# x^T loaded and split as it lands, V of four heads by chunks in eight banks, bias rows stored twice, pooling sums on VectorE

## The diff under test

x^T is made on the host and loaded in eight chunks of 128 channels by 1024 tokens. As each lands, ScalarE and VectorE multiply it by the norm's weight and split it; no block of x is turned on TensorE any more. 1/rms is applied afterwards: to V, q and the gates for each token as a scale of the eviction, to K by a multiply with a row of all tokens' scales that a matmul with ones spreads over the partitions (R). x is also loaded by blocks, for the sums of squares only. V of heads 0 to 3 is made at once, channel chunk by channel chunk, 512 wide, in all eight PSUM banks. The pooling sums move from GpSimd to VectorE; small constants come in one packed transfer. The bias is stored twice for each head, in a plain and a "past" variant. Slots for raw weights go from 10 to 9 beside a few new ones that are used later.

```diff
@@ the order of the steps
-    norm.0 x.0 norm.1 V.0.0 x.1 norm.2 norm.3 lin.q.0 x.2 norm.4 V.0.1 x.3 norm.5 V.0.2 x.4 norm.6 V.0.3 x.5
-    lin.q.1 V.0.4 norm.7 x.6 d.0 V.0.5 lin.q.2 x.7 bias V.0.6 lin.u.0 d.1 V.0.7 K.0.0 lin.u.1 d.2 K.0.1 lin.u.2
-    d.3 lin.q.3 lin.gp.0 lin.u.3 tp.q.0 tp.q.1 lin.gp.1 tp.z.0 lin.gp.2 tp.z.1 lin.map.0 lin.map.1 lambda
-    lin.map.2 lin.map.3
+    h.0 h.1 h.2 h.3 h.4 h.5 h.6 h.7 norm.0 norm.1 norm.2 norm.3 norm.4 norm.5 norm.6 norm.7 rstd
+    VX.0 VX.1 VX.2 VX.3 VX.4 VX.5 VX.6 VX.7 V.0.0 V.0.1 V.0.2 V.0.3 V.0.4 V.0.5 V.0.6 V.0.7 R bias
+    K.0.0 lin.gp.0 win K.0.1 lin.gp.1 d.0 lin.gp.2 lin.u.0 d.1 lin.gp.3 lin.u.1 d.2 lin.q.0 lin.u.2 d.3 lin.q.1 lin.q.2
+    lin.u.3 tp.z.0 lin.q.3 tp.z.1 tp.q.0 lin.map.0 lin.map.1 lambda tp.q.1 lin.map.2 lin.map.3
...
+    S.0 exp.0.1 exp.0.0 tp.map.0 K.1.0 diff.0 tp.map.1 K.1.1 PT.0 lin.ga.0 AV.0 lin.ga.1
+    S.1 exp.1.1 K.2.0 exp.1.0 lin.ga.2 diff.1 K.2.1 PT.1 lin.ga.3 AV.1 V.2.0 
+    S.2 exp.2.1 K.3.0 exp.2.0 gates V.2.1 diff.2 K.3.1 PT.2 V.2.2 AV.2 V.2.3
...
@@ ScalarE
+                if kind == "h":
+                    k = item[1]
...
+                    act.wait_ge(chunk_in[k], 16)
+                    act.activation(h_hi[:, k], x_raw[:, k], ACT.Copy, scale=g_col[:, k:k + 1]).then_inc(h_hi_ready, 1)
+                if kind == "rstd":
+                    act.wait_ge(x_ssq, TB)
+                    act.activation(std[:, :], ssq[:, :], ACT.Sqrt, scale=1.0 / D, bias=eps_col[:, 0:1]).then_inc(x_std, 1)
...
@@ VectorE
+                if kind == "h":
+                    k = item[1]
+                    dve.wait_ge(h_hi_ready, k + 1)
+                    dve.scalar_tensor_tensor(h_lo[:, k], x_raw[:, k], g_col[:, k:k + 1], f32(h_hi[:, k]), ALU.mult, ALU.subtract)\
+                        .then_inc(h_lo_ready, 1)
...
+                if kind == "win":
+
+                    step(dve.tensor_tensor(u_pad[:, :, PAD:], f32(h_hi[:, :, 0:P]), f32(h_lo[:, :, 0:P]), ALU.add))
+                    step(dve.tensor_tensor(u_pad[:, :, 0:PAD], f32(h_hi[:, :, 2 * P - PAD:2 * P]), f32(h_lo[:, :, 2 * P - PAD:2 * P]), ALU.add))
+                    step(dve.tensor_tensor(u_pad[:, :, PAD:], u_pad[:, :, PAD:], spread(scale_bc[:, 0:P], P), ALU.mult))
...
+                    double_window(0)
...
+                    dve.scalar_tensor_tensor(v_tok[:, item[2], heads, 1], v_bank(item), std[:, item[2]:item[2] + 1],
+                                             f32(v_tok[:, item[2], heads, 0]), ALU.mult, ALU.subtract).then_inc(lin_free["dve"], 1)
                 elif kind == "K":
                     c = cols(item[2], HALF)
-                    dve.wait_ge(kv_hi, kv)
-                    dve.tensor_tensor(k_t[:, 1, c], ps, f32(k_t[:, 0, c]), ALU.subtract).then_inc(lin_free["dve"], 1)
+                    dve.wait_ge(lin_full, LIN[item] + 1)
+                    dve.tensor_tensor(k_raw[:, c], ps, scale_bc[:, c], ALU.mult).then_inc(lin_free["dve"], 1)
@@ GpSimd
-            pool.dma_start(bias_rows.ap(), bias_sb.rearrange("h (a n) -> h a n", a=1).to_broadcast([HEADS, P, REL + 1]))\
-                .then_inc(bias_stored, 16)
...
+            pool.dma_start(bias_rows[0], twice(bias_sb)).then_inc(bias_stored, 16)
+            pool.dma_start(bias_rows[1], twice(bias_past)).then_inc(bias_stored, 16)
+            pool.wait_ge(bias_stored, 32)
@@ TensorE
+                if kind == "VX":
+
+                    k = item[1]
+                    pe.wait_ge(h_lo_ready, k + 1)
+                    wait_unit(units[0])
+                    for t in range(TB):
+                        for x, w in PASSES:
+                            ins = pe.matmul(lin_bank(("V", 0, t)), h_t[x][:, k, cols(t, P)], unit(units[0], w)[:, cols(k % 2, HALF)],
+                                            start=(k, x, w) == (0, 0, 1), stop=(k, x) == (KC - 1, 1))
```

More of the change, by code:

```diff
@@ L234, in number @@
             last = last and not ahead
-            if kind == "down" or not last:
+            if item == ("VX", KC - 1):
+                DONE[u] = ("lin_full", TB)
+            elif kind in ("down", "VX") or not last:
                 mids += 1
@@ L297, in build @@
         with ExitStack() as first:
-            h_t = sb("h_t", [P, TB, 2, KC, P], F32R, scope=first)
+            h_hi = sb("h_hi", [P, KC, S], F32R, scope=first)
+            with ExitStack() as raw:
+                x_raw = sb("x_raw", [P, KC, S], scope=raw)
+            h_lo = sb("h_lo", [P, KC, S], F32R, scope=first)
+        h_t = [h_hi, h_lo]
         late = ctx.enter_context(ExitStack())
@@ L318, in build @@
         with ExitStack() as first:
-            k_t = sb("k_t", [P, 2, S], F32R, scope=first)
+            k_hi = sb("k_hi", [P, S], F32R, scope=first)
+            with ExitStack() as raw:
+                k_raw = sb("k_raw", [P, S], scope=raw)
+            k_lo = sb("k_lo", [P, S], F32R, scope=first)
+        k_t = [k_hi, k_lo]
         w_hi_key = sb("w_hi_key", [P, KEY_HI, UNIT], F32R)
-        v_tok = sb("v_tok", [P, TB, 2, 2, P], F32R)
+        v_tok = sb("v_tok", [P, TB, 4, 2, P], F32R)
         with ExitStack() as first:
@@ L336, in build @@
         with ExitStack() as first:
-            early = sb("early", [P, 4, KC, PAD + P], scope=first)
+            early = sb("early", [P, 3, KC, PAD + P], scope=first)
         with ExitStack() as first:
@@ L353, in build @@
         bias = sb("bias", [P, S + 2 * P])
-        sub_bc = sb("sub_bc", [P, P])
-        inv_cnt = sb("inv_cnt", [P, GROUPS, P])
-        ident = sb("ident", [P, P])
+        pack = sb("pack", [P, PACKED])
+        g_col = sb("g_col", [P, KC])
+        with ExitStack() as first:
+            scale_bc = sb("scale_bc", [P, S], scope=first)
+        w_lo_scale = sb("w_lo_scale", [P, 1, UNIT], F32R)
         o_part = sb("o_part", [P, P])
         o_junk = sb("o_junk", [P, P])
-        past = sb("past", [P, 2])
+        q_scale = sb("q_scale", [P, 1])
         eps_col = sb("eps_col", [P, 2])
@@ L415, in build @@
         eps_set = sem("eps_set")
-        x_in = [sem(f"x_in{i}") for i in range(4)]
+        ones_set = sem("ones_set")
+        chunk_in = [sem(f"chunk_in{i}") for i in range(KC)]
+        h_hi_ready = sem("h_hi_ready")
+        h_lo_ready = sem("h_lo_ready")
+        x_in = [sem(f"x_in{i}") for i in range(len(x_tok))]
+        diag_ready = sem("diag_ready")
+        scale_full = sem("scale_full")
+        scale_copied = sem("scale_copied")
+        k_ready = sem("k_ready")
         w_landed = [sem(f"w_landed{i}") for i in range(len(raw_slots))]
@@ L505, in raw_unit, with v_heads, v_bank @@
             return raw_slots[RAW[u][0]]
+        def v_heads(item):
+            return slice(0, 4) if item[1] == 0 else slice(item[1] % 2 * 2, item[1] % 2 * 2 + 2)
+        def v_bank(item):
+            heads = v_heads(item)
+            width = heads.stop - heads.start
+            return lin_bank(item)[:, 0:width * P].rearrange("p (h n) -> p h n", h=width)
         def turned(w, part, k):
             return {"u": d_t, "map": z_t, "pp": map_t, "pa": o_t, "out": m_t, "up": h2_t}[w][:, part, k] \
-                if w in ("u", "map", "pp", "pa", "out", "up") else h_t[:, 0, part, k]
+                if w in ("u", "map", "pp", "pa", "out", "up") else h_t[part][:, k, 0:P]
         def round_to(item, part):
@@ L542, in load_x @@
             def load_x(t):
-                if t >= 4:
-                    sp.wait_ge(tp_full, TURN[("x", t - 4)] + 2)
-                sp.dma_start(x_tok[t % 4], x_blocks[t]).then_inc(x_in[t % 4], 16)
+                slot = t % len(x_tok)
+                if t >= len(x_tok):
+                    sp.wait_ge(x_ssq, t - len(x_tok) + 1)
+                sp.dma_start(x_tok[slot], x_blocks[t]).then_inc(x_in[slot], 16)
             for u in range(N_UNITS):
+                for k in range(KC):
+                    if CHUNK_AHEAD[k] == u:
+                        sp.dma_start(x_raw[:, k], x_chunks[k]).then_inc(chunk_in[k], 16)
                 for t in range(TB):
@@ L562, in _ @@
         def _(pool):
-            pool.dma_start(past[:, :], has_past.to_broadcast([P, 2])).then_inc(consts_in, 16)
-            pool.dma_start(inv_cnt.rearrange("p g n -> p (g n)"), inv_count.to_broadcast([P, GROUPS * P])).then_inc(consts_in, 16)
+            pool.memset(ones[:, :], 1.0).then_inc(ones_set, 1)
             pool.dma_start(table, rel_bias_table).then_inc(table_in, 16)
             pool.dma_start(select, bias_select).then_inc(table_in, 16)
-            for m in range(4):
-                pool.dma_start(lam_in[:, m], lambdas[m].to_broadcast([P, HD])).then_inc(lambdas_in, 16)
-            pool.dma_start(sub_bc[:, :], g_sub.to_broadcast([P, P])).then_inc(consts_in, 16)
             def load_near(h):
@@ L576, in load_near @@
                     pool.wait_ge(biased, 4 * (h - 1))
[L577 to L583, removed]
@@ new lines, in load_near, with twice @@
+                pool.dma_start(near[0:CHUNK, 0:CHUNK], shifted(0, 2 * P - 1, CHUNK, CHUNK)).then_inc(near_in[h % 2], 16)
```

(66 more changed lines are left out.)

287 lines of the change are left out of this document (151 added, 136 removed).

## The program it belongs to

```python
h = rms_norm(x, ln_mix_g)                       # x: 1024 tokens x 1024, float32
q, k, v, u, gate_logits = split(h @ w_in)       # w_in: 1024 x 6144
s = q @ k.T * HD**-0.5 + rel_bias               # 8 heads x 2 maps, visible chunks only
o = (softmax(s1) - lam * softmax(s2)) @ v       # per head, then rms_norm(o) * 0.2
z = windowed mean of u (2, 4, 8, 16) - u        # causal, 4 channel groups
y_pool = (z @ w_pool_grp) * pool_scale @ w_proj_pool
x = x + (sig(g_attn) * (o @ w_proj_attn) + sig(g_pool) * y_pool) @ w_out
x = x + relu(rms_norm(x) @ w_mlp_up)**2 @ w_mlp_down
return rms_norm(x)
```

## Baseline

| what | value |
|---|---|
| time, median of 3 runs | 502.06 us (502.03 to 503.62) |
| profiled execution, span of the slowest core (5) | 505.5 us |
| busy: PE / DVE / ACT / POOL | 440.7 / 339.5 / 251.0 / 129.4 us |
| PE busy of 0 to 140 us | 95.2 us |
| PE busy of 140 to 340 us | 199.0 us |
| PE busy of 340 to 505 us | 146.6 us |
| largest group: w_lo on DVE (L769) | 79 of 128x1024, 115.3 us |
| bias_rows stored (L626) | 1536 KB, 35.0 us to landing |
| moved by DMA | 83.72 MB |

### Profiler output for the unedited kernel

The page is one execution under the profiler, slowest core; times in us unless marked ns, Lnnn a source line. Parts: engine busy times, 40 slices in busy tenths (PEclk is TensorE's granted clock), DMA queues, the critical chain, the costliest instruction groups (busy, mean ns, idle before and its releaser), DMA issues.

```text
span 505.5 us, 6742 instructions; the slowest of 8 cores (489.1 to 505.5 us)
## 1 busy us (share of the span) xinstructions
PE 440.7 (87%) x2666; PEld 395.8 (78%) x2666; DVE 339.5 (67%) x373; ACT 251.0 (50%) x375; POOL 129.4 (26%) x93
## 2 busy tenths in 40 slices
PE   1377988947699999999999999997789898999995
PEld 1377877947678889998799998997778786888884
DVE  1399997425888685472664437578587699788842
ACT  2377552425736456342252343553555675776741
POOL 4059574002110201010100100005011393347530
PEclk9989898976899999999999999999789887888887
DMA  8867245779816144031160312646979996997001
GB/s 175 231 225 287 86 131 168 133 150 275 273 56 209 55 165 133 5 89 33 27 207 1 95 55 70 210 167 190 324 256 339 304 321 212 305 343 276 1 0 41
DMA packets 23838, 83.72 MB, mean 166 GB/s; under 512 B 3272, under 2 KB 3400, under 8 KB 23808
## 3 DMA queue, kind: packets, MB, share of 16 engines
q1 hardware_dynamic: 21600, 77.67, 46.3%
q0 software_dynamic: 2208, 5.63, 7.0%
HBM read 81.18 MB, written 2.10 MB: 165 GB/s over the span
## 4 chain that ended last, share of the span: by engine, by line
PE 61%; DVE 19%; DMA 11%; ACT 5%; issue 2%; SPq 0%; ACTq 0%; DVEq 0%
PE lin_ps L1004 15%; PE lin_ps L993 14%; PE s_ps L1107 10%; PE lin_ps L1030 8%; DVE w_lo L769 8%; DMA w_raw<-in_weights 7%; DMA x_two<-in_x 4%; PE s_ps L1091 2%; PE lin_ps L1091 2%; PE s_ps L1052 2%; ACT w_hi L659 2%; PE tp_ps L927 2%; PE s_ps L1078 2%; DVE h_t L791 1%; DVE w_lo_map L769 1%
## 5 line engine op out<-in xcount | busy, mean ns | idle before, releaser
L769 DVE TENSOR_TENSOR w_lo<-w_raw,w_hi 128x1024 fp32r<-128x1024 f32 x79 | 115.3, 1472 | 45.6 <-ACT w_hi L659 45.2
L659 ACT ACTIVATE w_hi<-w_raw 128x1024 fp32r<-128x1024 f32 x88 | 92.1, 1055 | 56.8 <-DMA w_raw<-in_weights 31.7
L993 PE MATMUL lin_ps<-w_hi,h_t 128*128 128x256 f32 x512 | 96.4, 290 | 0.0
L993 PE MATMUL lin_ps<-w_lo,h_t 128*128 128x256 f32 x256 | 76.1, 297 | 12.8 <-DVE w_lo L769 5.8
L993 PEld LDWEIGHTS lin_ps<-w_hi,h_t 128*128 128x128 f32 x512 | 83.2, 200 | 0.0
L1004 PE MATMUL lin_ps<-h_t,w_hi 128*128 128x512 f32 x256 | 80.0, 393 | 0.0
L993 PEld LDWEIGHTS lin_ps<-w_lo,h_t 128*128 128x128 f32 x256 | 51.1, 199 | 15.9 <-DVE w_lo L769 8.3
L1004 PEld LDWEIGHTS lin_ps<-h_t,w_hi 128*128 128x128 f32 x256 | 47.2, 188 | 11.1 <-issue 1.4
L1004 PE MATMUL lin_ps<-h_t,w_lo 128*128 128x512 f32 x128 | 49.9, 390 | 0.0
L579 POOL DMA_DIRECT2D bias<-bias_rows x16 | 8.9, 556 | 121.9 <-DVE s_ps L845 66.6
L1030 PE MATMUL lin_ps<-w_hi,h_t 128*128 128x256 f32 x192 | 38.8, 302 | 0.0
(11 more groups left out here) (254 smaller groups left out, 962.7 us busy)
## 6 DMA issues: line engine op xcount, KB each, us to landing
w_raw<-in_weights SPq DMA_DIRECT2D x96, 512.0 KB, 5.6
w_raw_map<-in_weights SPq DMA_DIRECT2D x13, 512.0 KB, 6.3
w_raw_end<-in_weights SPq DMA_DIRECT2D x8, 512.0 KB, 5.1
w_raw_own<-in_weights SPq DMA_DIRECT2D x6, 512.0 KB, 7.2
x_two<-in_x SPq DMA_DIRECT2D x4, 512.0 KB, 11.5
bias_rows<-bias POOLq DMA_DIRECT2D x1, 1536.0 KB, 35.0
probs<-in_weights SPq DMA_DIRECT2D x3, 512.0 KB, 7.5
w_raw_pt<-in_weights SPq DMA_DIRECT2D x3, 512.0 KB, 6.5
```

The lines of the kernel that those rows point to most:

```text
L659: act.activation(unit(u, 0), raw_unit(u), ACT.Copy).then_inc(w_hi_ready, 1)
L769: dve.tensor_tensor(unit(u, 1), raw_unit(u), f32(unit(u, 0)), ALU.subtract).then_inc(w_lo_ready, 1)
L993: ins = pe.matmul(lin_bank(item)[:, 0:COLS], h_t[:, t, x, k], unit(units[k // 4], w)[:, cols(k % 4)], start=(k, x, w) == (0, 0, 1), stop=( ...
```

## Expected

Data and VectorE were taken to bound the kernel up to the first scores at 139.1 us, TensorE from there to 340; 10 us at the start plus 26 in attention, less 8, gave about 28 us: 474 us, range 462 to 488.

## On the chip

Slower: a run takes 1.1% more time than it did.

The changed kernel took 508.97 us (median of 4 runs, 506.8 to 512.33) against 502.84 us for the kernel before: 1.0111 times as long, with a 95% interval of 1.0069 to 1.0153. It is slower by about 6 us, where 474 us was forecast.

A forecast was written before the change was run, and what follows sets the result against it.

The forecast's parts named there:

- First scores at about 129 us: Start of the kernel: the first score matmul comes at about 129 us, where it came at 139.1 before.
- 97 of work: TensorE before first scores: 43.5 us V, 11 K, 35 twelve groups of q, u and gp, 6 map, 2 turns.
- 6 of half clock: Start, before the first scores: about 6 us put down to TensorE running at half clock.
- 8 of held banks: Start, before first scores: about 8 us while norms, rstd and the V evictions keep the banks.
- 6 of waits for data: Start, before the first scores: some 6 us of waits for data.
- the gain of 10 us: Start of the kernel: the 10 us it was to save, added to 26 us in attention.
- The rival on the slower side: VectorE's added work delays first scores to about 150 us, each head's chain sets attention; 506 us; slower given 0.05.
- Attention loses about 26 us of TensorE work: Attention stage: 23 us of V and the last gp group, 2.9 us, move ahead of the first scores.
- 8 taken off for waits: Off the 36 us sum: 8 us, for softmax chain waits in attention and the MLP end giving nothing back.
- The MLP end gives nothing back: End of the kernel: the MLP part, near its DMA limit, yields no gain.
- GpSimd no longer beside VectorE: Start: without GpSimd's pooling sums alongside, VectorE's splits, 2.3 us on average there, were to run as alone, 1.2.

## Afterwards

### Why the prediction was wrong

The forecast was 474 us, 28 us less than before; measured were 508.97 us, 6 us more.

**The main cause: the window sums of the pooling branch moved to VectorE, into a place of its order that it reaches only after TensorE has done the u group before, and the next u group on TensorE cannot start without them.** (A u group is the product of one group's window sums with its weights.) The changed kernel's first score matmul starts at 147.5 us on average over the cores, the one before had it at 134.5. With the same sums on the same engine, made two steps earlier, it starts at 136.7; with the sums of the four groups left out, at 131.5. So these sums cost the start 16.0 us, 10.8 of it by their place in the order and 5.2 by their amount, which is 10.4 us of VectorE's work. The chain, for the second and third group: TensorE ends a u group; ScalarE evicts it and then makes a high part of weights; VectorE makes the low part and only then begins the next group's sums; ScalarE and VectorE split these into halves; TensorE starts the next u group. From the end of one to the start of the next this took 8 us, and TensorE had 2.9 us of other work for it. (The first group has no u group before it; its sums stood behind the splits of K and of three units of weights in the same way. The fourth has two other groups ahead of it.) TensorE waited 7.7, 5.1, 4.9 and 0.6 us ahead of the four, and behind the long waits took 5.2 us for a group that takes 2.9, because the granted clock was at 0.50 there, its lower level of 1.2 GHz.

Point by point:

- *"First scores at about 129 us."* This is the step that failed first; on the slowest core of each profile they came at 150.0 us after 139.1 before, on average over the cores at 147.5 after 134.5. The forecast had added up 12 us to the first matmul, 97 of work, 6 of half clock, 8 of held banks and 6 of waits for data. Measured on the slowest core are 13.6 us to the first matmul, 111.9 us of busy TensorE where the forecast had 103, and 24.5 us of waits where it had 14. Of these waits 18.4 us stand ahead of the u groups, and 4.5 are for the banks of V. The early part was sound: V of four heads ran from 13.6 to 59.6 us. What was missing is the coupling. The 16 us of window work were counted as VectorE's time, and not as a part of a chain from one u group of TensorE to the next. With the four groups' sums left out the first scores come at 131.5 us, near the forecast; but the gain of 10 us had been taken from the slowest core's 139.1, and against the average of before, 134.5, it would be 3.
- *The rival on the slower side, which I gave 5%: VectorE delays the first scores to about 150 us, and the time is 506 us.* That is close to what happened (150.0 us on the slowest core, 508.97 us in all), though more by the order of VectorE's steps than by their number, and with attention shorter, not longer. The chance was far too low: both orders could be read in the program.
- *"Attention loses about 26 us of TensorE work," 8 taken off for waits, so some 18 us of time.* This step failed too. From first to last scores TensorE was busy 192.2 of 193 us before and 176.3 of 188 after: 15.9 us of work less, of which 5.2 came through as time. The forecast had counted what leaves the stage and not what enters it: by the strides of 0.36 us a triple, 23 us of V, 2.9 of the last gp group (gates of the pooling branch) and 5.8 of two pp groups go out, but four blocks of V for the last pair (11.5 us) and AV of head 6 (2.0 us) come in, which had stood behind the last scores. That is an estimate of 18 net. The waits in the stage went from 0.8 to 11.5 us. Before, AV of heads 0, 2, 4 and 6 came only behind the next head's diff; the changed order puts every AV one group behind its PT. After five of the eight heads' AV was moved behind the next head's diff again, the waits were 6.0 us, and attention with all behind it 7.2 us shorter. So about half of these waits too were a matter of order.
- *"The MLP end gives nothing back."* Nearly so: at like clocks the part behind the last scores took 167.4 us after 168.7, though TensorE works 7 us less there (136.4 after 143.6). A start 13.0 us longer, attention 5.2 us shorter and this 1.3 us add up to 6.5 us more; 6.1 were measured.
- *GpSimd no longer beside VectorE.* Right: from 28 to 82 us a weight split takes 1222 ns on average where it had 2304 while GpSimd made the sums. The Trainium skill, "SBUF — State Buffer", section "SBUF: two separate sides", says that VectorE with two SBUF inputs and GpSimd share a port pair, which one of them holds for a whole instruction. The trace of before agrees: splits of 3.1 to 3.4 us stood beside GpSimd's operations of 3.0 to 3.3 us, where one alone took 1.2.

The gains were thus real in kind, smaller than forecast, and the order of steps ate them. With both orders mended (sums two steps earlier, AV behind the next diff) the kernel measured 0.9782 times the kernel before (0.9700 to 0.9864), which rests on two of its ten runs, where the changed kernel on the same chip measured 1.0179 (1.0120 to 1.0238). Over all ten the median is 502.54 us after 506.28 before, and its best run took 490.16 us. That is still 16 us above the forecast. Not settled are the bank wait of V (4.5 us), the wait ahead of the first u group (6.5 us even with the sums earlier) and the last PT (7.9 us), and how much of the rest each is worth. What x^T by chunks, the eight banks and the small bias store bring one by one was not tried.

### What to carry to other kernels

When work moves from an engine that ran ahead by itself into one that goes step by step, ask two things at each step: who needs its result, and what stands ahead of it in the new engine's order. Here the sums stood behind a weight split that came only after TensorE's own previous group, so that TensorE in the end waited for itself, and 11 us hung on the place and 5 on the amount.

Where an engine waits for several things, compare the ends of all of them with its start, and read in the program which it needs. Here the profile named an eviction that ended 0.04 us ahead of the real one, the low half of d. What gave it away is that with the sums earlier that eviction was over 1.2 us before, and TensorE still waited.

When work is taken out of a full stage, count what enters it as well, and look at what stands between its dependent steps: here PT and AV, which had the next head's scores and diff between them for every second head and now have one group. Two landmarks per core, such as first and last score matmul, tell losses and gains apart that one total hides; but a step that crosses a landmark (AV of head 6) looks like a gain, and cores are to be compared at like clocks.

### What the runs showed of the hardware

Pairs of cores (0 and 1, 2 and 3, and so on) are in some runs granted less clock than the rest. A pair at a mean of 0.90 or less stood in one of eight runs of the changed kernel, in all five with the window sums earlier, in four of five with AV later, in eight of ten with both, in three of four with the sums on GpSimd, in none of four with the window steps left out, and in six of the twenty runs of the kernel before beside these. The stretch of 180 to 220 us in one run of the kernel with the sums earlier, core 7 and then core 0 (PE, PEld, DVE, ACT, POOL busy, granted clock):

```profile
180.00:220.00 40.00, 38.69 (x229) 34.77 (x228) 21.43 (x29) 16.44 (x28) 2.09 (x3) 0.81 0.20 60
```
```profile
180.00:220.00 40.00, 38.17 (x248) 33.39 (x247) 22.85 (x31) 15.80 (x28) 3.39 (x5) 1.00 0.11 31
```

Core 7 is at 0.81, neither of the two levels of 1.2 and 2.4 GHz; it does 229 matmuls where core 0 does 248, and needs 196.0 us for attention instead of 188.2. So in a kernel whose slowest core counts, 11 us won at the start did not show in the total.

The Trainium skill, "TensorE: Matmul & The Clock Gate", Part 1, in its note on the peak-current limiter, tells of a third level of 13/16 (0.8125) that takes a whole die once three of its cores run dense matmuls. The 0.81 agrees, and in this stretch all four cores of that die, 4 to 7, have it. Two things differ. In the changed kernel all eight cores go through the same stretch at 1.00. And it does not always take a die: from 220 to 260 us of the same run cores 4 and 5 are at 0.81 and cores 6 and 7 at 0.93, and in the profile of the kernel before, from 420 to 460 us, cores 0, 1, 4 and 5 are at 0.79 to 0.81 and the other four at 0.96 or 1.00.

What draws it stays open. That a denser kernel does is a tempting reading, as both changes of order have more such runs than the changed kernel; but the kernel with the sums on GpSimd, the slowest of all, has them in three of four runs, and the one with the window steps left out in none. That count also hangs on where the line is drawn, as its lowest pairs stand at 0.903 to 0.913 in all four runs.

GpSimd spent 3.3, 5.5 and 6.4 us between issues of the small shifted loads of the bias ("issue", with nothing that it waited for in the profile). The six loads for two heads took it from 73.8 to 93.3 us, which put off the window sums that had been placed on GpSimd behind them.
